# Who multiplies a sublayer's rows by the gate row: VectorE, or GpSimd for all token tiles but the last

**Profile.** How to read it: one execution, slowest core, us unless ns; L and a number is a source line. 1 busy time by engine, 2 the same in 40 slices (tenths; PEclk the granted TensorE clock), 3 DMA queues, 4 the chain that set the end, 5 groups by cost and what they waited for, 6 DMA issues and landing times.

```text
span 4157.2 us, 51144 instructions
## 1 busy us (share of the span) xinstructions
PE 3920.0 (94%) x18864; PEld 3156.5 (76%) x18864; DVE 2233.9 (54%) x3413; ACT 1336.8 (32%) x1774; POOL 1392.8 (34%) x1012
## 2 busy tenths in 40 slices
PE   7999897999998989999999899999898999999999
PEld 6888785877886848857888778888685857777887
DVE  4666746136776371356732357777735357724334
ACT  3222644242224152252232431111324253334223
POOL 2444341435553202203333223322130404553443
PEclk9999999999999999999999999999999999999999
DMA  5455221224442101101222123323110202222222
GB/s 195 175 182 182 81 87 46 91 72 151 151 151 81 68 1 51 46 1 41 71 71 71 51 92 121 111 107 115 61 68 11 86 1 71 93 100 81 91 101 81
DMA packets 57220, 364.69 MB, mean 88 GB/s; under 512 B 5744, under 2 KB 12144, under 8 KB 13936
## 3 DMA queue, kind: packets, MB, share of 16 engines
q1 hardware_dynamic: 42064, 271.11, 18.5%
q10 hardware_dynamic: 15008, 91.49, 5.8%
HBM read 360.49 MB, written 2.10 MB: 87 GB/s over the span
## 4 chain that ended last, share of the span: by engine, by line
issue 61%; POOL 23%; PE 16%; POOLq 0%; DVE 0%; ACT 0%; DVEq 0%; ACTq 0%
POOL b_wlo L585 23%; PE ps L1731 5%; PE ps L1733 5%; PE ps L1732 5%; PE ps L1754 0%; POOLq L599 0%; DVE b_y L1227 0%; POOLq L601 0%; DVE b_x L1231 0%; DVE b_y L1282 0%; PE ps L1816 0%; ACT b_whi L626 0%; PE ps L1803 0%; ACT b_xout L692 0%; DVE b_small L1229 0%
## 5 line engine op out<-in xcount | busy, mean ns | idle before, releaser
L585 POOL TENSOR_TENSOR b_wlo<-b_raw,b_whi 128x512 fp32r<-128x512 f32 x1008 | 1392.6, 1414 | 2743.8 <-ACT b_whi L626 2743.8
L1731 PE MATMUL ps<-b_hhi,b_whi 128*128 128x512 f32 x3032 | 1121.2, 370 | 16.0 <-POOL b_wlo L585 6.2
L1732 PE MATMUL ps<-b_hlo,b_whi 128*128 128x512 f32 x3032 | 1109.5, 366 | 0.0
L1733 PE MATMUL ps<-b_hhi,b_wlo 128*128 128x512 f32 x3032 | 1109.4, 366 | 0.0
L626 ACT ACTIVATE b_whi<-b_raw 128x2048 fp32r<-128x2048 f32 x252 | 481.2, 1910 | 941.5 <-PE ps L1733 915.8
L1731 PEld LDWEIGHTS ps<-b_hhi,b_whi 128*128 128x128 f32 x3032 | 573.8, 189 | 115.4 <-issue 14.6
L1732 PEld LDWEIGHTS ps<-b_hlo,b_whi 128*128 128x128 f32 x3032 | 574.2, 189 | 92.8 <-issue 1.9
L1733 PEld LDWEIGHTS ps<-b_hhi,b_wlo 128*128 128x128 f32 x3032 | 573.5, 189 | 93.7
L1175 DVE SCALAR_TENSOR_TENSOR b_macc<-b_mraw,b_csil,b_macc 128x256 f32<-128x256 f32 x868 | 500.9, 633 | 7.0
L1282 DVE TENSOR_TENSOR b_y<-ps,b_y 128x512 f32<-128x512 f32 x496 | 334.5, 688 | 251.9 <-PE ps L1733 251.9
L1731 PE MATMUL ps<-b_whi,b_dhi 128*128 128x512 f32 x992 | 398.2, 401 | 18.5 <-DVE b_y L1282 13.2
(11 more groups left out here) (302 smaller groups left out, 4729.9 us busy)
## 6 DMA issues: line engine op xcount, KB each, us to landing
b_raw<-panels SPq DMA_DIRECT2D x252, 1024.0 KB, 4.8
b_mraw<-mod_panels ACTq DMA_DIRECT2D x78, 1024.0 KB, 4.9
b_y<-mod_panels ACTq DMA_DIRECT2D x3, 1024.0 KB, 15.8
b_xin<-xT SPq DMA_DIRECT2D x1, 2048.0 KB, 25.5
b_mraw<-mod_panels SPq DMA_DIRECT2D x2, 1024.0 KB, 19.0
b_rope<-rope ACTq DMA_DIRECT2D x4, 512.0 KB, 3.6
outT<-b_xout SPq DMA_DIRECT2D x4, 512.0 KB, 3.6
b_mod<-mod_panels ACTq DMA_DIRECT2D x1, 1024.0 KB, 21.1
```

What stands on the lines that cost most here:

```text
L585: ins = pool.tensor_tensor(wlo[:, s, c], raw[:, s, c], whi[:, s, c].bitcast(F32), ALU.subtract)
L1731: pe.matmul(out, a[0], b[0], start=first, stop=False)
L1732: pe.matmul(out, a[0], b[1], start=False, stop=False)
L1733: return pe.matmul(out, a[1], b[0], start=False, stop=last)
```

**Timings so far.**

| what | before |
|---|---|
| time, median of 3 runs | 4164.0 us (4158.54 to 4168.63) |
| profiled execution, its own time | 4159.26 us |
| its span | 4157.2 us |
| TensorE busy | 3920.0 us (94%) |
| VectorE busy | 2233.9 us (54%) |
| ScalarE busy | 1336.8 us (32%) |
| GpSimd busy | 1392.8 us (34%) |
| gate product (L1227, VectorE, 32 times) | 41.8 us, mean 1305 ns |
| scaled sum into x (L1231, VectorE, 32 times) | 43.6 us, mean 1363 ns |
| low part of a panel's quarter (L585, GpSimd, 1008 times) | 1392.6 us, mean 1414 ns |

**Reference program.**

```python
def sandwich(x, fn, g_pre, g_post, shift, scale, gate, res_w):
    h = modulate(rmsnorm(x, g_pre), shift, scale)
    y = rmsnorm(fn(h), g_post)
    return x + res_w * gate[:, None, :] * y
...
        x = x + gx1 * _rms_norm(_token_mixer(h, kv_ctx, rope, lp, lam, lam_init), g_post_mix[l])
        hm = _modulate(x, g_pre_mlp[l], sx2, cx2)
        x = x + gx2 * _rms_norm(_sq_relu_mlp(hm, w_ff1[l], w_ff2[l]), g_post_mlp[l])
```

**Modification.** GpSimd makes the gate product of every token tile but the last of each norm, after the low part of the first panel of the next sublayer. VectorE keeps the product of the last tile, and waits for GpSimd's product ahead of the scaled sum of the others.

```diff
             upto = next_panel(st) + 1 if st in NEXT else n_panels
             low_parts(done, upto)
             done = upto
+            pool.wait_ge(*at("gate_rows", st))
+            for t in TILES(NORMS[st][0][0])[:-1]:
+                pool.wait_ge(*at("ss", (st, "post", t)))
+                pool.tensor_tensor(yt[:, t, :], yt[:, t, :], grow[:, group_of(t), :], ALU.mult).then_inc(*up("gated_y", (st, t)))
...
                     if t == 0:
                         dve.wait_ge(*at("gate_rows", st))
-                    dve.wait_ge(*at("ss", (st, "post", t)))
-                    dve.tensor_tensor(yt[:, t, :], yt[:, t, :], grow[:, group_of(t), :], ALU.mult).then_inc(*up("gated_y", (st, t)))
+                    last = t == post[0] // P - 1
+                    if last:
+                        dve.wait_ge(*at("ss", (st, "post", t)))
+                        dve.tensor_tensor(yt[:, t, :], yt[:, t, :], grow[:, group_of(t), :], ALU.mult).then_inc(*up("last_gated", (st, t)))
                     dve.wait_ge(*at("root", (st, "post", t)))
                     chain(dve.reciprocal(stat[:, 0, t:t + 1], stat[:, 0, t:t + 1]))
-                    dve.wait_ge(*at("gated_y", (st, t)))
+                    dve.wait_ge(*at("last_gated" if last else "gated_y", (st, t)))
                     dve.scalar_tensor_tensor(x[:, t, :], yt[:, t, :], stat[:, 0, t:t + 1], x[:, t, :], ALU.mult, ALU.add)\
                        .then_inc(*up("x_new", (st, t)))
```

**Estimate beforehand.** The prediction took the last token tile's way through ScalarE and VectorE to bound each norm, with VectorE setting the pace after feed-forward sublayers. About -3 us there and +12 us after mixers gave +9 us: 4173 us, range 4164 to 4183.

**Outcome.** New time over old: 1.0055, so slower.

The changed kernel takes 4184.5 us, the median of 5 runs, beside 4160.1 us for the kernel before, whose median is now over 5 runs too: ratio 1.0055, interval 1.0044 to 1.0066, so slower by 24.4 us. The profiled execution took 4186.88 us.

What follows compares the result with a forecast made beforehand.

Steps and rivals of the forecast that it cites:

- The side: Whole kernel: slower than before, +9 us; chance of slower by over 0.2% put at 0.52.
- The two engines slow each other.: Norms: beside GpSimd, VectorE's product takes 2.17 and scaled sum 2.12 instead of 1.28 us; GpSimd's quarters 6.02 instead of 5.02.
- After the feed-forward sublayers: n1, n3, n5, n7: 0.4 us gained in each norm of four tiles, 2 us in n5, about -3 us together.
- 4.1 us a tile: Norms after feed-forward sublayers: with two tiles in flight, a tile takes some 4.1 us in place of 4.6.
- After the mixers: n2, n4, n6: first scaled sum late and ScalarE's later sums delayed, about 4 us in each, +12 us together.
- the first new row: After a mixer: first scaled sum ends near 3770.6 instead of 3767.8, so 2.8 us late.
- The turn through ScalarE to the third product: After a mixer: ScalarE sums tile t+2 only after tile t's new row, so the slower product costs another 1.4 us or so.
- The product's own length: GpSimd's gate product of 1024 columns: estimated 2.5 us, from 1.25 us for a quarter panel of 512 columns.
- GpSimd being free in time after feed-forward sublayers: n1, n3, n5, n7: GpSimd is free by 431.7 us, before the first sum of squares at 432.8 us.
- its being late after mixers: n2, n4, n6: GpSimd makes the low part until 3766.73, or 3765.7 undisturbed; VectorE had begun its product at 3763.41.
- The way to 4155 us: Other side: low part's overlap smaller in n2, n4, products not slowing VectorE; saving of 25 times 1.21 us shows in part.

**Why the prediction was wrong.**

The forecast was 4173 us with a range of 4164 to 4183 us; the kernel took 4184.5 us. The side was right, the loss of 24 us was more than twice the 9 us forecast.

**The main cause.** The kernel lost 24.4 us because the products on GpSimd made VectorE wait: GpSimd's product and VectorE's instructions of two kinds, those with two SBUF inputs and the scaled copy, exclude each other, for whole instructions. The product was not moved out of VectorE's way: on GpSimd it shuts these instructions out for its whole 2.35 us, where as VectorE's own it took 1.21 us. With products of this shape added to the unchanged kernel, for which nobody waits within a norm, it took 38.9 us longer. With GpSimd's product in the changed kernel replaced by a fill of nearly the same length that reads nothing (the gate product of these tiles is left out), the norms lost 13.4 of the 22.3 us by which they had grown, and the kernel took 11.3 us more than the kernel before instead of 24.4. The Trainium skill states it in "SBUF — State Buffer", section "Who interferes with whom": a VectorE instruction with two SBUF inputs contends with a GpSimd instruction that reads SBUF, and the loser is blocked for the whole instruction. The trace agrees: a scaled sum of 1.28 us took 3.31 us and ended 1.08 us after the product that it met.

**"The two engines slow each other."** This is the step that failed. The forecast read a product of 2.17 and a scaled sum of 2.12 us beside GpSimd's low part as a slowing of 0.84 to 0.96 us per instruction, and put about 2.1 us on the first scaled sum after a mixer. Those rows, from a norm after a mixer (n6) in the kernel before, showed a wait for the end of one GpSimd instruction, and GpSimd's there were quarters of 512 columns, 1.25 us each: the sum ended at 3767.82 us, 1.09 us after the quarters (3766.73), just as in the changed kernel it ends 1.08 us after the product. The new product has 1024 columns and takes 2.35 us, so the wait is up to 2.1 us. The forecast also left the scaled copy out: 0.75 us alone, it was held to 2.7 to 2.9 us in n5, a norm of six tiles after a feed-forward sublayer, and all copies together took 40.6 instead of 27.0 us.

**After the feed-forward sublayers: 3 us gained was forecast, 6.2 us were lost.** A tile in n5 took 4.58 us before, 1.21 us of it the product, which leaves 3.37 us. The forecast's 4.1 us a tile leaves 0.7 us for everything that might slow it; 5.37 us were measured, since the copy held behind the product (2.68 us, 1.93 too long) also holds back the sums of the next tile. With the product in quarters of 256 columns, where nothing waits longer than about one of them, the loss in these norms fell from 6.2 to 1.6 us.

**After the mixers: +12 us was forecast, +16.1 us came.** The order of events was forecast rightly, and the terms were mis-sized. In n6, a norm of four tiles, the first new row came 3.71 us later, not 2.8. GpSimd's product began 2.3 us after the place of VectorE's, as forecast, and took 2.4 us, about as forecast; the sum behind it took 3.31 us where the forecast had put about 2.1. Told as causes, 0.65 of the 3.71 us is the wait for GpSimd's low part (measured by itself with that wait put into the kernel before), 1.03 us the longer product (first sum issued 6.06 us after the first sum of squares began, 5.03 with VectorE's product just as late), and 2.03 us the sum held behind the second product (3.31 - 1.28). The turn through ScalarE to the third product then cost another 1.1 us, forecast at 1.4. Together 4.8 us in n6; 6.6 us in n4 with its six tiles, where the forecast had taken 4 for each.

**What held.** The product's own length (2.5 us estimated, 2.34 to 2.41 us undisturbed), GpSimd being free in time after feed-forward sublayers, and its being late after mixers. The way to 4155 us, in which the products do not slow VectorE, did not occur. With the fill in place of the product the norms after the mixers stayed 8.7 us longer than before; how that divides between the wait for the low part (1.9 us when tried alone), the longer instruction and the later turns through ScalarE was not run by itself and stays open.

**What to carry to other kernels.**

In this kernel GpSimd was no second VectorE for work between SBUF tiles. Before work is moved there, add up the time of the instructions on both engines that were seen to exclude each other (VectorE's with two SBUF inputs and its scaled copies, GpSimd's that read SBUF), and take the sum, not the larger of the two, as the least time of the stretch. A row in which an instruction takes longer than its like is read by asking which instruction of the other engine it ended behind; the wait then scales with the length of the instruction that is put there. The first scaled sum in n6 was held 0.38 us beside GpSimd instructions of 0.73 us, 0.84 us beside those of 1.25 us, and 2.03 us beside those of 2.4 us. What GpSimd could do here beside VectorE's two-input work is what only writes (sums of 1.28 us beside a fill); what VectorE could do beside GpSimd's product is the sum that takes one of its inputs from PSUM (1.28 us for two, as before).

**What the runs showed of the hardware.**

- A wait for the other engine is booked as the instruction's own busy time, on both sides: the scaled sum showed 3.31 us for 1.28, and the product 3.48 us for 2.4 where the sum had come 0.06 us before it. Busy shares therefore hide it: VectorE's busy time fell by 8.5 us for 33.3 us of work taken away.
- A GpSimd fill left every two-input scaled sum at 1.28 or 1.29 us and still held the one-input scaled copy, 2.58 instead of 0.75 us. That copy moves 1024 columns in 0.75 us where the two-input product takes 1.21. The Trainium skill, "SBUF — State Buffer", section "Who interferes with whom", puts both down to ports: a two-input instruction meets only GpSimd's reads, while a copy in a two-port mode takes the whole pair. The fill's rows agree; that the copy runs in such a mode is inferred from its speed.
- Cutting GpSimd's product into quarters shortens waits but not the work: 0.73 us for 256 columns (median), 2.9 us for four, beside 2.39 us for the whole (median).
